# Head normalisation on ScalarE, an earlier load of w_b and row turns woven between the Fourier transforms

**Profiler page.** The page is one execution under the profiler, slowest core; times in us unless marked ns, Lnnn a source line. Parts: engine busy times, 40 slices in busy tenths (PEclk is TensorE's granted clock), DMA queues, the critical chain, the costliest instruction groups (busy, mean ns, idle before and its releaser), DMA issues.

```text
span 1249.3 us, 15142 instructions
## 1 busy us (share of the span) xinstructions
PE 1100.8 (88%) x5687; PEld 901.1 (72%) x5688; DVE 694.1 (56%) x979; ACT 466.6 (37%) x576; POOL 162.0 (13%) x132
## 2 busy tenths in 40 slices
PE   6899999999999979999899999839999999999710
PEld 1498889999999974666666668727888777877500
DVE  0499982221211115666736339664478788897548
ACT  1432222233223243221212000214478878887522
POOL 3000000000000000000002128400012112112056
PEclk9899999999999998999989989759999999999865
DMA  9744632222222621001612151423699999999552
GB/s 326 256 165 153 219 119 70 68 68 84 86 68 68 185 68 68 1 0 41 203 68 74 62 215 46 177 79 126 250 328 389 388 388 382 384 382 401 199 185 84
DMA packets 110505, 216.08 MB, mean 173 GB/s; under 512 B 3297, under 2 KB 44501, under 8 KB 110457
## 3 DMA queue, kind: packets, MB, share of 16 engines
q1 hardware_dynamic: 103277, 190.65, 43.2%
q0 software_dynamic: 4592, 15.40, 3.6%
q10 hardware_dynamic: 2592, 9.44, 1.9%
HBM read 193.92 MB, written 21.55 MB: 172 GB/s over the span
## 4 chain that ended last, share of the span: by engine, by line
PE 58%; DVE 16%; DMA 16%; ACT 4%; issue 4%; SPq 1%; POOL 0%; DVEq 0%; POOLq 0%; ACTq 0%
PE bank L952 13%; PE bank L953 13%; PE bank L954 13%; DMA z<-w_gate 12%; PE bank L1218 4%; DVE g_hl L1671 2%; PE bank L1103 2%; DVE z L1396 2%; ACT g_hl L832 2%; PE bank L943 2%; DMA r<-w_ada 2%; PE bank L1121 1%; PE bank L1220 1%; DVE z L1836 1%; PE bank L972 1%
## 5 line engine op out<-in xcount | busy, mean ns | idle before, releaser
L952 PE MATMUL bank<-hT_hi,w_hl 128*128 128x320 f32 x832 | 258.5, 311 | 1.1 <-DVE w_hl L1352 1.1
L953 PE MATMUL bank<-hT_lo,w_hl 128*128 128x320 f32 x832 | 257.1, 309 | 0.0
L954 PE MATMUL bank<-hT_hi,w_hl 128*128 128x320 f32 x832 | 255.2, 307 | 0.0
L952 PEld LDWEIGHTS bank<-hT_hi,w_hl 128*128 128x128 f32 x832 | 156.6, 188 | 7.3 <-issue 5.2
L954 PEld LDWEIGHTS bank<-hT_hi,w_hl 128*128 128x128 f32 x832 | 156.6, 188 | 0.0
L953 PEld LDWEIGHTS bank<-hT_lo,w_hl 128*128 128x128 f32 x832 | 156.3, 188 | 0.0
L1352 DVE TENSOR_TENSOR w_hl<-r,w_hl 128x1024 fp32r<-128x1024 f32 x52 | 63.5, 1222 | 138.3 <-ACT w_hl L671 138.2
L1671 DVE TENSOR_TENSOR g_hl<-z,g_hl 128x2048 fp32r<-128x2048 f32 x32 | 72.0, 2288 | 33.5 <-ACT g_hl L832 33.5
L671 ACT ACTIVATE w_hl<-r 128x1024 fp32r<-128x1024 f32 x52 | 54.8, 1055 | 80.3 <-PE bank L954 80.3
L1671 DVE TENSOR_TENSOR d_hl<-z,d_hl 128x2048 fp32r<-128x2048 f32 x32 | 71.9, 2288 | 22.2 <-ACT d_hl L832 21.2
L593 POOL TENSOR_TENSOR z<-z 128x640 f32<-128x640 f32 x8 | 17.1, 2136 | 508.8 <-DVE z L1615 508.8
(11 more groups left out here) (324 smaller groups left out, 2006.5 us busy)
## 6 DMA issues: line engine op xcount, KB each, us to landing
z<-w_gate SPq DMA_DIRECT2D x16, 2048.0 KB, 12.3
z<-w_up SPq DMA_DIRECT2D x16, 2048.0 KB, 11.7
z<-w_down SPq DMA_DIRECT2D x16, 2048.0 KB, 12.0
r<-w_in SPq DMA_DIRECT2D x26, 1024.0 KB, 5.3
z<-w_ada SPq DMA_DIRECT2D x8, 2048.0 KB, 7.9
y_d<-r ACTq DMA_DIRECT2D x18, 512.0 KB, 6.6
r<-w_ada SPq DMA_DIRECT2D x3, 2048.0 KB, 15.2
y_d<-zeros SPq DMA_DIRECT2D x1, 4608.0 KB, 19.6
```

Source lines behind the costliest of these rows:

```text
L952: MM(dst, sta(0), mov(0), start=start, stop=False)
L953: MM(dst, sta(0), mov(1), start=False, stop=False)
L954: return MM(dst, sta(1), mov(0), start=False, stop=stop)
```

**Old kernel.**

| What | us |
|---|---|
| median of three runs | 1248.92 |
| the three runs | 1248.66 to 1255.69 |
| time of the profiled execution | 1251.15 |
| its span, first to last instruction | 1249.3 |
| TensorE matmul busy | 1100.8 |
| VectorE busy | 694.1 |
| ScalarE busy | 466.6 |

**Computes.**

```python
hsum = (hs[:, :N_HEADS] + jnp.flip(hs[:, N_HEADS:], axis=2)).transpose(0, 2, 1, 3)
mu = jnp.mean(hsum, axis=-1, keepdims=True)
var = jnp.mean(jnp.square(hsum - mu), axis=-1, keepdims=True)
hn = ((hsum - mu) * lax.rsqrt(var + LN_EPS)).reshape(B, L, D_MLSTM) * g_head
y_a = (jax.nn.sigmoid(o.astype(jnp.float32)) * hn).astype(x.dtype) @ w_a
uf = u.astype(jnp.float32).reshape(B, L, N_FGROUPS, FGROUP_DIM)
y_f = jnp.real(jnp.fft.fft2(uf, axes=(1, 3), norm="ortho")).reshape(B, L, D_FOURIER).astype(x.dtype)
y_b = y_f @ w_b
merged = jax.nn.sigmoid(g_a) * y_a + jax.nn.sigmoid(g_b) * y_b
```

**Patch.** ScalarE now normalises all heads. For heads 0 to 2 VectorE writes the variance plus epsilon after round 5 and the scale and the negative scaled mean after round 6, and ScalarE does 15 tiles of 128 by 256 before its copies of `four_a`; head 3 follows after those copies. w_b is loaded in twelve pieces into columns of keys, queries and states that are no longer read once the last head's scores are made, right behind the Fourier tables, and no longer behind the last round's matmuls. The folds write into `r1` without the spare copy: the first half goes ahead of the first gating, the second half behind the second. The eight groups of turns go in pairs: two ahead of the second Fourier transforms, two pairs between them, the last pair behind them, in other PSUM banks.

```diff
-        wb_near = r1[:, 0:2048].rearrange("p (n d) -> p n d", n=2)
-        wb_far = r1[:, 2048:4096].rearrange("p (n d) -> p n d", n=2)
-        wb_even = wb_near
-        wb_spare = r1[:, 4096:5120]
-        wb_odd = [r1[:, 3072:4096], r1[:, 2048:3072]]
+        K2_AT = ZK * T + 2 * NL * HALF + 3 * P
+        wb_near = [zf[:, K2_AT:K2_AT + 1024], zf[:, 4 * T:4 * T + 1024]]
+        wb_far = [[zf[:, K2_AT + 1024 + b * 512:K2_AT + 1536 + b * 512] for b in range(2)],
+                  [zf[:, K2_AT + 2048:K2_AT + 2560], zf[:, ZV * T + 4112:ZV * T + 4624]]]
+        wb_even = r1[:, 0:2048].rearrange("p (n d) -> p n d", n=2)
+        wb_odd = r1[:, 2048:4096].rearrange("p (n d) -> p n d", n=2)
...
+            wb_rows = a["w_b"][0].rearrange("(n g f) d -> g f n d", n=2, g=2)
+            for n in range(2):
+                for g in range(2):
+                    sp.dma_start(wb_near[n][64 * g:64 * g + 64, :], wb_rows[g, 0:64, n, :]).then_inc(wb_loaded, 16)
+                    for b in range(2):
+                        sp.dma_start(wb_far[n][b][64 * g:64 * g + 64, :], wb_rows[g, 64:128, n, b * 512:(b + 1) * 512]).then_inc(wb_loaded, 16)
             sp.wait_ge(unit_mm, 32)
-            wb_rows = a["w_b"][0].rearrange("(n g f) d -> g f n d", n=2, g=2)
-            for g in range(2):
-                sp.dma_start(wb_near[64 * g:64 * g + 64, :, :], wb_rows[g, 0:64]).then_inc(wb_loaded, 16)
-                sp.dma_start(wb_far[64 * g:64 * g + 64, :, :], wb_rows[g, 64:128]).then_inc(wb_loaded, 16)
             sp.dma_start(wa_sb, a["w_a"][0].rearrange("(k p) n -> p k n", p=P)).then_inc(wa_loaded, 16)
...
+            def normed(n, hs):
+                act.wait_ge(var_ready, n)
+                A(rstd4[:, :, hs], rstd4[:, :, hs], ACT.Sqrt).then_inc(std_ready, 1)
+                act.wait_ge(hn_scaled, n)
+                for h in range(H)[hs]:
+                    for tt in range(NT):
+                        v = hsum[:, tt, h * HD:(h + 1) * HD]
+                        last = A(v, v, ACT.Identity, scale=rstd4[:, tt, h:h + 1], bias=mv4[:, tt, h, 1:2])
+                    last.then_inc(hn_ready, 1)
+
+            normed(1, slice(0, 3))
             for tt in range(NT):
                 act.wait_ge(four_a_mm, tt + 1)
                 A(four_a[:, tt].rearrange("p c g f -> p g c f"), bank[tt % 2][:, :].rearrange("p (g c f) -> p g c f", g=NG, c=2), ACT.Copy).then_inc(four_a_out, 1)
-            act.wait_ge(var_ready, 1)
-            A(rstd[:, :], rstd[:, :], ACT.Sqrt).then_inc(std_ready, 1)
+            normed(2, slice(3, 4))
             act.wait_ge(four_mm, 1)
             A(four_p[:, 0, :], bank[2][:, 0:HALF], ACT.Copy).then_inc(four_out, 1)
...
             act.wait_ge(four_mm, 3)
-            A(four_p[:, 1, :], bank[4][:, 0:HALF], ACT.Copy).then_inc(four_out, 1)
...
             act.wait_ge(four_mm, 6)
-            A(four_mid[:, :], bank[7][0:NG, 0:HALF], ACT.Copy).then_inc(four_out, 1)
...
+            def turn_hn(k):
+                pe.wait_ge(hn_ready, k // 2 + 1)
+                if k >= 2:
+                    pe.wait_ge(yin_ready, k - 1)
+                for tt in range(NL):
+                    last = turn(bank[TB[k % 2]][:, tt * P:(tt + 1) * P], hsum[:, tt, k * P:(k + 1) * P])
+                last.then_inc(hn_turned, 1)
+                turn(bank[TBC[k % 2]][:, 0:P], hsum[:, NL, k * P:(k + 1) * P]).then_inc(hn_turned, 1)
+
+            TB, TBC = (5, 7), (6, 4)
             cos_c, sin_c = t128_sb[:, P:2 * P], t128_sb[:, 2 * P:3 * P]
+            pe.wait_ge(unit_out, 32)
+            turn_hn(0)
+            turn_hn(1)
             even(bank[2][:, 0:HALF], 0).then_inc(four_mm, 1)
             odd(bank[3][:, 0:ODD], 0).then_inc(four_mm, 1)
-            even(bank[4][:, 0:HALF], 1).then_inc(four_mm, 1)
+            turn_hn(2)
+            turn_hn(3)
+            pe.wait_ge(four_out, 1)
+            even(bank[2][:, 0:HALF], 1).then_inc(four_mm, 1)
             for n in range(2):
                 MM(bank[1][:, n * P:(n + 1) * P], pair(NL, 0, n), cos_c, start=True, stop=True)
             for n in range(2):
                 last = MM(bank[1][:, (2 + n) * P:(3 + n) * P], pair(NL, 1, n), sin_c, start=True, stop=True)
             last.then_inc(four_mm, 1)
+            turn_hn(4)
+            turn_hn(5)
             odd(bank[0][:, 0:ODD], 1)
             for n in range(2):
                 last = MM(bank[0][:, (2 + n) * P:(3 + n) * P], pair(NL, 1, n), cos_c, start=True, stop=True)
             last.then_inc(four_mm, 1)
-            pe.wait_ge(unit_out, 30)
+            pe.wait_ge(four_out, 2)
             for s in range(NL):
-                last = MM(bank[7][0:NG, 0:HALF], four_a[:, s, 1, :, 0:1].rearrange("p g o -> p (g o)"), four_l[:, 0, s, :], start=(s == 0), stop=(s == NL - 1))
+                last = MM(bank[3][0:NG, 0:HALF], four_a[:, s, 1, :, 0:1].rearrange("p g o -> p (g o)"), four_l[:, 0, s, :], start=(s == 0), stop=(s == NL - 1))
             last.then_inc(four_mm, 1)

-            pe.wait_ge(unit_out, 32)
+            turn_hn(6)
+            turn_hn(7)
             pe.wait_ge(four_out, 8)
-            TB = ((6, 7), (4, 5))
-            for k in range(KT):
-                pe.wait_ge(hn_ready, k // 2 + 1)
-                if k >= 2:
-                    pe.wait_ge(yin_ready, k - 1)
-                for tt in range(NL):
-                    last = turn(bank[TB[k % 2][0]][:, tt * P:(tt + 1) * P], hsum[:, tt, k * P:(k + 1) * P])
-                last.then_inc(hn_turned, 1)
-                turn(bank[TB[k % 2][1]][:, 0:P], hsum[:, NL, k * P:(k + 1) * P]).then_inc(hn_turned, 1)
-            pe.wait_ge(wb_folded, 5)
+            pe.wait_ge(wb_folded, 6)
             pe.wait_ge(four_loaded, 48)

...
+            def norm_scale(n, hs):
+                dve.wait_ge(std_ready, n)
+                then(V.reciprocal(rstd4[:, :, hs], rstd4[:, :, hs]))
+                V.scalar_tensor_tensor(out=mv4[:, :, hs, 1], in0=mv4[:, :, hs, 0], scalar=-1.0, in1=rstd4[:, :, hs], op0=ALU.mult, op1=ALU.mult).then_inc(hn_scaled, 1)
+
             for q in range(8):
                 if q + 1 < 8:
...
                 if q % 2 == 1:
                     dve.wait_ge(unit_out, 4 * q + 4)
                     row_stats([(tt, q // 2) for tt in range(NL)])
-
-            V.tensor_scalar_add(rstd[:, :], mv[:, :, 1], EPS).then_inc(var_ready, 1)
-            dve.wait_ge(std_ready, 1)
-            then(V.reciprocal(rstd[:, :], rstd[:, :]))
-
-            def normed(h):
-                for tt in range(NT):
-                    v = hsum[:, tt, h * HD:(h + 1) * HD]
-                    n = 4 * tt + h
-                    last = V.tensor_scalar(v, v, mv[:, n, 0:1], rstd[:, n:n + 1], ALU.subtract, ALU.mult)
-                last.then_inc(hn_ready, 1)
-
-            TB = ((6, 7), (4, 5))
+                if q == 5:
+                    V.tensor_scalar_add(rstd4[:, :, 0:3], mv4[:, :, 0:3, 1], EPS).then_inc(var_ready, 1)
+                if q == 6:
+                    norm_scale(1, slice(0, 3))
+
+            V.tensor_scalar_add(rstd4[:, :, 3:4], mv4[:, :, 3:4, 1], EPS).then_inc(var_ready, 1)
+
...
             def gated(k):

-                for (lo, hi), b, c in (((0, TL), 0, 1), ((TL, T), 1, 2)):
+                for (lo, hi), src, c in (((0, TL), bank[TB[k % 2]][:, :], 1), ((TL, T), bank[TBC[k % 2]][:, 0:P], 2)):
                     dve.wait_ge(hn_turned, 2 * k + c)
-                    last = V.scalar_tensor_tensor(out=z[:, ZO + k, lo:hi], in0=bank[TB[k % 2][b]][:, 0:hi - lo], scalar=cols[:, 68 + k:69 + k],
+                    last = V.scalar_tensor_tensor(out=z[:, ZO + k, lo:hi], in0=src, scalar=cols[:, 68 + k:69 + k],
                                                   in1=z[:, ZO + k, lo:hi], op0=ALU.mult, op1=ALU.mult)
                 last.then_inc(yin_ready, 1)

-            normed(0)
-            normed(1)
-            dve.wait_ge(wb_loaded, 16 * 4)
+            def fold_wb(n, near, far, b=slice(0, 1024)):
+                V.scalar_tensor_tensor(out=wb_odd[:, n, b], in0=near, scalar=neg_keep[:, 0:1], in1=far, op0=ALU.mult, op1=ALU.add).then_inc(wb_folded, 1)
+                V.scalar_tensor_tensor(out=wb_even[:, n, b], in0=far, scalar=row_keep[:, 0:1], in1=near, op0=ALU.mult, op1=ALU.add).then_inc(wb_folded, 1)
+
+            dve.wait_ge(wb_loaded, 16 * 12)
             dve.wait_ge(pool_setup, 10)
-            for n in range(2):
-                V.scalar_tensor_tensor(out=wb_spare if n == 0 else wb_odd[1], in0=wb_near[:, n, :], scalar=neg_keep[:, 0:1], in1=wb_far[:, n, :], op0=ALU.mult, op1=ALU.add).then_inc(wb_folded, 1)
-                dve.wait_ge(wb_folded, 2 * n + 1)
-                V.scalar_tensor_tensor(out=wb_even[:, n, :], in0=wb_far[:, n, :], scalar=row_keep[:, 0:1], in1=wb_near[:, n, :], op0=ALU.mult, op1=ALU.add).then_inc(wb_folded, 1)
-                dve.wait_ge(wb_folded, 2 * n + 2)
-            V.tensor_copy(wb_odd[0], wb_spare).then_inc(wb_folded, 1)
+            fold_wb(0, wb_near[0], zf[:, K2_AT + 1024:K2_AT + 2048])
```

(22 more changed lines are left out.)

**Predicted.** The prediction took TensorE itself as the limit from the last four_a copy on; 7.5 + 3.4 - 0.3, about 10.5 us of gain, gave 1238.4 us, range 1234.0 to 1244.0.

**Outcome.** The kernel now needs 1.0% less time.

The changed kernel took 1238.09 us (median of five runs, 1234.62 to 1240.17), the kernel before 1248.92 (five runs, 1245.39 to 1255.69), 10.83 us more. The ratio is 0.9899 with a 95% interval from 0.9873 to 0.9924; it goes by all runs, while the two medians alone give 0.9913. The profiled execution took 1234.62 us, its span is 1232.9 us. Over the span matmul busy went to 1090.4 us, VectorE to 687.3, ScalarE to 476.7, and the granted clock to 0.946 on the mean.

What follows compares the result with a forecast made beforehand.

Steps and rivals of the forecast that it cites:

- The step that made TensorE the limit: From the last four_a copy to y_b: second transforms 10.4 us, turns 5.1, new waits half a microsecond; y_b near 619.0.
- 3.4 us to a clock that stays up: In y's first column tile, 15.50 us before: TensorE kept busy should hold its clock, giving 3.4 us at most.
- The way to the slower side: Before y_b: turns wait for gatings and PSUM copies, clock halves, 15.5 us take 31; time about 1257 us.
- ScalarE's tiles at 0.4 us each: In ScalarE's idle 13.08 us before its first four_a copy: 15 normalising tiles near 0.4 us each, about 6 us.
- The 0.3 us for VectorE's small operations in the rounds: In rounds 5 and 6: VectorE's extra small operations cost perhaps 0.3 us.
- 7.5 + 3.4 - 0.3: Gain summed: y_b earlier by 7.5 us, clock 3.4, less 0.3 for VectorE's operations; about 10.5 us, lasting to the end.

**Why the prediction was right.**

**What made it faster.** The main cause is that TensorE no longer waits for VectorE between the Fourier transforms and y. VectorE prepares the weights w_b (the folds), normalises the heads, and gates each group of transposed head tiles out of PSUM; TensorE makes these transpositions (the turns). In the kernel before, w_b came late, and the turns stood behind the transforms: TensorE then stood still for 5.46 us, 4.95 of them for VectorE, and its clock fell to 0.50. Now w_b is there in time, ScalarE normalises, and folds and gatings run beside the transforms. From the first matmul of the Fourier branch to the first of y_b the kernel took 28.54 us before and 20.83 after, and y's first column tile went from 15.54 to 12.10 us. Together that is 11.15 us, beside 10.83 in the medians (1248.92 and 1238.09).

**The three parts need each other.** Asking for w_b late again, with all else of the change left, gave back 8.27 of the 11.15 us; putting the turns behind the transforms again, 2.61; normalising on VectorE again, 1.45. But the early load alone, added to the kernel before, won only 4.41 us. Of these, 1.36 lay ahead of y_b: the fold started earlier, and then the first gating waited 1.36 us for a turn that TensorE still made behind its transforms. The other 3.05 came from a clock that was back sooner, and no run shows why. The chain of waits gave w_b 10.20 us in the kernel before, but VectorE idled for it in only the last 1.87. Ahead of that it waited 3.55 us for a square root from ScalarE and then normalised two heads. The change takes that wait away as well, by making the root earlier; what this is worth by itself was not tested. Without the other two parts there was little for the early load to uncover; with them, its lateness cost 8.27.

**The step that made TensorE the limit held.** The prediction said that from ScalarE's last copy of the first transform on TensorE alone would set the time, and summed 10.4 us of second transforms, 5.1 of turns and 0.5 of new waits, 16.0 together. The changed kernel took 10.11 + 4.73 = 14.84, TensorE's pieces following each other, and the new waits did not come. (From 603.20 us the sum ends at 619.2; the prediction wrote near 619.0.)

**The clock held.** The prediction gave 3.4 us to a clock that stays up; it was 1.00 throughout, and y's first column tile took 12.10 us instead of 15.54. That this was the clock, and not the load of the output projection's weights (w_out) beside it, was shown by adding matmuls whose result is not used to the kernel before, where TensorE waited: the clock stayed at 1.00 and the tile took 12.10 us, with that load running at 420 GB/s. The clock has a share in the stretch ahead of y_b too, which the prediction did not name: the last ten turns, which y_b waits for, took 2.37 us at the fallen clock, and ten turns took 1.25 with the added matmuls. That makes some 1.1 us more, so about 4.5 of the 11.15 us in all, an estimate from these rows. The way to the slower side, by which TensorE would wait for gatings and run the transforms at half clock, did not happen: it was VectorE that waited for turns, up to 3.32 us, and not TensorE for gatings.

**A term mis-sized, and made up for.** The prediction put ScalarE's tiles at 0.4 us each, from a copy of 128x512 that took 0.60. They took 7.48 / 15 = 0.50 us. So ScalarE came free later, and from the first matmul of the Fourier branch to the first turn it took 6.15 us, where the copies had been done after 5.43. The 0.72 us lost there and the 1.2 us won on TensorE's pieces partly offset each other: the prediction had 619.0 - 597.77 = 21.2 us for the stretch up to y_b, measured were 20.83. The 0.3 us for VectorE's small operations in the rounds came to 0.09: from the first row tile of the sixth round to the first matmul of the Fourier branch it was 27.46 us before and 27.55 after.

The Trainium skill has a price for such a tile: "ScalarE: Activation LUTs", section "What ACT_TABLE_LOAD costs", gives 186 ns and 0.833 ns for each element of a row, some 93 ns more for each operand of one value per partition, and an overlap of some 93 ns back to back. For 256 elements with scale and bias from such operands that makes 186 + 213 + 186 - 93 = 492 ns, an estimate from the page; the trace agrees, with 499.

**What was luck.** By stretches the forecast was 7.5 + 3.4 - 0.3 = 10.6 us and 7.71 + 3.44 - 0.09 = 11.06 were measured, so the mechanism and its sizes were right. That the median came within 0.3 us of the forecast (1238.09 and 1238.4) is partly luck: the five runs of the changed kernel span 5.55 us, and by the ratio of all runs the gain is 12.6 us, with an interval from 9.5 to 15.9.

**Nothing was given back later.** From the first matmul of the Fourier branch to the last of y, the changed kernel took 117.80 us (714.49 - 596.69) and the kernel before 128.95 (726.72 - 597.77): the same 11.15.

**What to carry to other kernels.**

The length that a transfer has on the chain of waits is not what its removal is worth: look at how long the engine that waits for it was idle, and at what that engine waits for next. When several small parts queue between two engines, take one part at a time out of the finished change, not only add it to the old kernel: here the early load was worth 8.27 us one way and 4.41 the other. And weave independent matmuls between the ones that wait for another engine: here that saved 2.61 us. The clock did not need it: with the turns behind the transforms again, but less work for VectorE between them, it stayed at 1.00 and y's first tile took 12.10 us.

**What the runs showed of the hardware.**

TensorE's clock fell after pauses of 1.89 and 1.80 us between groups of turns in the kernel before. It stayed at 1.00 where the turns stood behind the transforms in the changed kernel and the pauses were 0.54 and 0.18 us, though VectorE set the pace in both. The length of one pause does not decide it: in the last round of the kernel before, TensorE paused for 2.45 us, and the clock of that stretch was 1.00 (columns as in the windows above):

```profile
582.00:598.00 16.00, 13.55 (x65) 11.58 (x64) 10.48 (x38) 2.93 (x8) 0.00 (x0) 1.00 0.00 1
```

A clock that has fallen costs the work behind the pauses too: 3.44 us in y's first tile.

Loads into 64 partitions ran at about half the rate of loads into 128. These windows are of the changed kernel with w_b asked for late (DMA share and GB/s are the last two columns); in the first one w_b is on its way in pieces of 64 partitions, in the second w_a with all 128:

```profile
602.00:606.00 4.00, 3.51 (x21) 3.24 (x22) 0.00 (x0) 0.53 (x2) 0.00 (x0) 1.00 1.06 215
...
614.00:618.00 4.00, 4.00 (x15) 3.42 (x14) 4.00 (x8) 1.22 (x4) 0.00 (x0) 0.53 1.02 408
```

The DMA engines are full in both, at 215 and 408 GB/s. The Trainium skill says so as well: by "SBUF — State Buffer", section "Door 1: The DMA port swizzle (why `[64,N]` ≈ `[32,N]`)", 64 partitions reach half of the 16 ports, some 218 of 436 GB/s, and the trace agrees for the 64, at 215; for the 128 it shows somewhat less, 408. The length of the rows is not the reason: in the kernel before, w_b's pieces had rows as long as w_a's, 1024 values, and it was 216 GB/s from 606 to 610 us for w_b and 410 from 614 to 618 for w_a.
